# A hybrid mLSTM and forgetting-attention layer on eight cores: six start-up loads move from ahead of the head/tail branch to behind it

### What is the reference?

```python
def rmsnorm(x, w):
    xf = x.astype(jnp.float32)
    y = xf * lax.rsqrt(jnp.mean(xf * xf, axis=-1, keepdims=True) + EPS)
    return (y * w.astype(jnp.float32)).astype(x.dtype)

# x (4, 4096, 1024) float32, w_in (1024, 8216)
h = rmsnorm(x, norm_mix_pre[l])
proj = h @ w_in[l]
(q_m, k_m, v_m, i_m, f_m, o_m, q_f, k_f, v_f, f_f, g_a, g_b) = jnp.split(proj, offsets, axis=-1)
h_a = mlstm_chunkwise(q_m, k_m, v_m, log_i, log_f)      # then per-head norm, output gate
h_b = forgetting_attention(q_f, k_f, v_f, log_fg)
merged = sigmoid(g_a + b_gate_a) * (h_a @ w_branch_a) + sigmoid(g_b + b_gate_b) * (h_b @ w_branch_b)
x = x + rmsnorm(merged @ w_out[l], norm_mix_post[l])
x = x + rmsnorm(conv_ffn(rmsnorm(x, norm_ffn_pre[l])), norm_ffn_post[l])
```

### What was edited?

The six loads behind the first three leave the common function `first_sp` and become the first statements of `mem_sp`, which both programs call behind the conditional. Their order, buffers, sizes and semaphores stay as they were. Nothing changes for the other engines.

```diff
@@ first_sp
         load_x(e, 0)
         e.dma_start(out=wpre_bc.ap, in_=vec["norm_mix_pre"].partition_broadcast(P)).then_inc(*wpre_ld.inc(0))
         e.dma_start(out=cst0.ap, in_=cst0_d[:, :]).then_inc(*cst0_ld.inc(0))
+
+    first_at = [x.lo for x in (xin0[0], wpre_bc, cst0)]
+
+    def mem_sp(e):
+        def scaled(b):
+            if b in hf.LOAD_AT:
+                load_w(e, hf.LOAD_AT[b])
+            if b >= (5 if head else 8):
+                load_x(e, b + 4)
+
         load_x(e, 1)
         load_w(e, 0)
         load_x(e, 2)
         load_x(e, 3)
         load_x(e, 4)
         load_w(e, 1)
-
-    first_at = [x.lo for x in xin0[:5] + [wst[0], wst[1], wpre_bc, cst0]]
-
-    def mem_sp(e):
-        def scaled(b):
-            ...
         if head:
             for j in range(2, 12):
                 load_w(e, j)
```

### What did one profiled run look like?

How to read it: one execution, slowest core, us unless ns; L and a number is a source line. 1 busy time by engine, 2 the same in 40 slices (tenths; PEclk the granted TensorE clock), 3 DMA queues, 4 the chain that set the end, 5 groups by cost and what they waited for, 6 DMA issues and landing times.

```text
span 1571.2 us, 35111 instructions; the slowest of 8 cores (1567.9 to 1571.2 us)
## 1 busy us (share of the span) xinstructions
PE 1513.2 (96%) x12084; PEld 931.9 (59%) x12084; DVE 682.4 (43%) x1386; ACT 976.0 (62%) x1919; POOL 368.3 (23%) x495
## 2 busy tenths in 40 slices
PE   4889999999999999999999999999998999999998
PEld 2445555557777777777777765555544544455463
DVE  4666445452222222222222222322277858649493
ACT  4675557566888888888888884222266536436262
POOL 1010002010101111111111013323274334334343
PEclk9999999999999999999999999999998999999999
DMA  9652005001515362525232316222176644346361
GB/s 293 211 184 71 18 18 68 21 22 24 68 34 67 52 92 51 74 49 61 48 54 49 83 29 151 86 89 108 57 224 242 235 120 155 104 144 202 112 191 41
DMA packets 106150, 157.21 MB, mean 100 GB/s; under 512 B 73328, under 2 KB 75632, under 8 KB 102384
## 3 DMA queue, kind: packets, MB, share of 16 engines
q1 hardware_dynamic: 75616, 129.07, 26.8%
q0 software_dynamic: 30208, 25.69, 11.6%
q10 hardware_dynamic: 144, 0.10, 0.0%
HBM read 159.04 MB, written 27.79 MB: 119 GB/s over the span
## 4 chain that ended last, share of the span: by engine, by line
PE 86%; ACT 4%; issue 3%; DVE 3%; DMA 2%; POOL 1%; SPq 0%; DVEq 0%; ACTq 0%; POOLq 0%
PE psum L2036 15%; PE psum L1726 11%; PE psum L473 10%; PE psum L1483 10%; PE psum L1459 10%; PE psum L1445 9%; PE psum L2056 8%; PE psum L1439 7%; PE psum L503 3%; ACT arena L1562 2%; DMA arena<-x 1%; PE psum L1831 1%; PE psum L438 1%; PE psum L573 1%; DVE arena L1020 1%
## 5 line engine op out<-in xcount | busy, mean ns | idle before, releaser
L1562 ACT ACTIVATE arena<-psum,arena 128x384 bf16<-128x384 f32 (+4 forms) x872 | 506.3, 593 | 85.8 <-PE psum L1459 54.6
L1483 PE MATMUL psum<-arena 128*128 128x129 bf16 x2856 | 304.8, 220 | 0.3 <-POOL arena L1659 0.2
L1459 PE MATMUL psum<-arena 128*128 128x384 bf16 (+4 forms) x872 | 288.5, 331 | 3.8 <-ACT arena L1562 3.2
L1570 DVE CAST arena<-psum 128x512 bf16<-128x512 f32 (+3 forms) x170 | 106.0, 624 | 409.0 <-PE psum L1445 251.8
L1483 PEld LDWEIGHTS psum<-arena 128*128 128x128 bf16 x2856 | 218.8, 98 | 86.3 <-issue 0.9
L2036 PE MATMUL psum<-arena 128*128 128x384 bf16 (+2 forms) x1408 | 253.8, 344 | 8.7 <-DVE arena L1890 3.5
L1445 PE MATMUL psum<-arena 128*128 128x512 bf16 (+3 forms) x832 | 238.6, 350 | 0.0
L2151 DVE SCALAR_TENSOR_TENSOR arena<-psum,arena 128x383 f32<-128x383 f32 (+2 forms) x352 | 219.0, 646 | 43.0 <-POOL arena L2220 15.3
L2036 PEld LDWEIGHTS psum<-arena 128*128 128x128 bf16 x1408 | 138.9, 99 | 123.5 <-issue 15.6
L473 PE MATMUL psum<-arena 128*128 128x512 bf16 x880 | 204.4, 383 | 3.6 <-ACT arena L712 2.0
L1726 PE MATMUL psum<-arena 128*128 128x416 bf16 (+1 forms) x984 | 174.4, 340 | 0.5 <-POOL arena L1623 0.5
(11 more groups left out here) (149 smaller groups left out, 1416.9 us busy)
## 6 DMA issues: line engine op xcount, KB each, us to landing
arena<-wup_scr SPq DMA_DIRECT2D x88, 512.0 KB, 4.2
arena<-x SPq DMA_DIRECT2D x34, 512.0 KB, 4.3
arena<-w_merge SPq DMA_DIRECT2D x32, 512.0 KB, 5.7
arena<-w_mem SPq DMA_DIRECT2D x12, 1024.0 KB, 8.8
wup_scr<-w_up POOLq DMA_DIRECT2D x11, 1024.0 KB, 9.1
arena<-w_fox POOLq DMA_DIRECT2D x24, 256.0 KB, 10.0
arena<-x SPq DMA_DIRECT2D x6, 1024.0 KB, 8.3
out<-arena SPq DMA_DIRECT2D x12, 512.0 KB, 2.8
```

Source lines behind the costliest of these rows:

```text
L1459: e.matmul(bank(lgb)[:, 0:a.hi - a.c0], lhsT=kT[s_].ap[:, a.j * P:(a.j + 1) * P], rhs=qT[s_].ap[:, eb0 * P + a.c0:eb0 * P + a.hi], start=T ...
L1483: ins = e.matmul(bank(acc[i // 2])[:, (i % 2) * 129:(i % 2) * 129 + 129], lhsT=pt.ap[:, i * P:(i + 1) * P], rhs=vx[s_].ap[:, a.j, :], star ...
L1562: e.activation(out=pT[n % 6].ap[:, a.c0:a.hi], in_=bank(LG[n % 2])[:, 0:a.hi - a.c0], func=AF.Exp, scale=QSCALE, bias=bias_c.ap[:, n % NSH ...
L1570: e.tensor_copy(out=o_, in_=i_).then_inc(*prj_dve.inc(pc.m))
```

### How long did it take before?

| | before |
|---|---|
| time, median of 3 | 1573.65 us |
| profiled execution: time, span of its slowest core (core 3, a tail core) | 1572.8 us, 1571.2 us |
| spans of the head cores 0, 2, 4, 6 | 1567.9, 1569.7, 1569.2, 1570.5 us |
| spans of the tail cores 1, 3, 5, 7 | 1570.2, 1571.2, 1569.4, 1570.0 us |
| PE busy, share of the span | 1513.2 us, 96% |
| chain that ended last, share of PE | 86% |
| core 3, first packets of the instruction queues | between 9 and 10 us |
| first instruction of POOL behind the conditional, cores 1, 3, 5, 7 | 11.85, 11.64, 10.91, 13.00 us |
| first load of SP behind the conditional, cores 1, 3, 5, 7 | 20.69, 18.70, 19.91, 22.43 us |

### Did it help?

The kernel needs nearly the same time, 0.42% more.

The changed kernel takes 1579.49 us (median of 7 executions) against 1573.91 us in the executions beside it: ratio 1.0042, 95% interval 1.0031 to 1.0053. It is slower by 0.42%, which is 6.6 us; the two medians lie 5.6 us apart. Some executions ran in a slower state, in which the cores of a die show a lower clock; ratios and medians of spans leave them out.

The account below looks back on a forecast made before the run. PE was taken to bound the whole kernel, with tail cores waiting for loads in the first 25 us. The weight landing unchanged near 22.2 us, the terms summed to 0 to 1 us: 1574.2 us, range 1571.2 to 1580.3 us.

Parts of the forecast that it names:

- no change: Whole kernel: time within 0.2% of before, chance 0.63.
- PE waits for the second weight half at the start, and a later weight makes a later end: Tail cores, first 25 us: the cast idles until the weight lands at 22.22 us; nearly all added delay reaches the end.
- Most of the delay behind the branch is queueing behind the loads: SP's branch on tail cores: most of the 11.4 us gap is queueing; with 1.1 MB ahead the fetch takes 3 us.
- SP issues again on a tail core near 8.5 us: Tail cores, behind SP's branch: past the condition at 5.5 us plus 3 us of fetch, data flowing from about 10.5.
- 4 MB at 342 GB/s, 11.7 us: Tail cores, six moved loads: transfer takes 11.7 us from about 10.5, so the weight lands near 22.2 us, as before.
- The strongest way to the slower side: Tail cores: fetch costs 11.4 us whatever the load, weight lands 5.3 us late, about 1579.5 us; slower by over 0.2%: 0.27.
- The other engines start some 4 us earlier on tail cores: Tail cores, behind the branch: other engines start some 4 us earlier, a gain mostly hidden by the weight's landing.
- SP of a head core past the branch by 5.5 us, head cores within 1 us: Head cores, start: the branch falls through, SP passes by about 5.5 us while three loads run; times stay within 1 us.

### Why was the prediction wrong?

It held "no change" for the likeliest case, at 1574.2 us, and gave a chance of 0.27 to "slower by over 0.2%". The kernel became slower by 0.42%, to 1579.49 us, inside the stated range but near its upper end.

**Main cause.** SP, the engine that issues the loads, now issues the first of the six moved ones (its fourth load) on tail cores at 9.2 to 10.5 us instead of 2.45, since reading the core's number and fetching the tail program stand ahead of it. The DMA engines run dry: on core 3, a tail core, 2 GB/s between 8 and 12 us, where 348 had flowed. The second weight half, last of the six loads, is cast 5.3 us later on average (27.46 against 22.20 us over the four tail cores), PE waits 5.9 to 6.1 us for it, and PE is 96% busy over the whole span, so little gives it back: the medians of the tail spans rise by about 6 us. What shows it is a kernel with all nine loads ahead of the branch, the six only started at 9.5 to 10.5 us: its tail cores lost 5.3 us. The branch itself is not needed for the loss. Nor are the later loads: with these held back until the weight had landed, the changed kernel's tail cores lost the same 6 us. A weaker sign is the changed kernel with SP's two programs swapped in memory: on one tail core SP was through at 4.6 us and the weight was cast at 22.35 us, as before the change, but there the neighbouring core loaded late too, and this one moved 401 GB/s.

Point by point:

- *PE waits for the second weight half at the start, and a later weight makes a later end.* Right. The cast waited 5.43 us for the weight on core 3, PE 6.09 us for the cast. PE of the four tail cores was 4.2 to 6.8 us later near 165 us, and the spans of these executions were longer by 2.7 to 6.8 us.
- *Most of the delay behind the branch is queueing behind the loads.* Right in direction. With only three loads ahead, the gap of SP between two loads fell from 11.4 to 8.1 us on core 3 and from 14.0 to 7.7 us on core 1; the fetch alone fell on core 1 from 7.3 us (branch at 13.4, next load at 20.69) to 2.7 us. But what it saved had been hidden under 4 MB of running loads before, and what was left of it now stood in front of them. The Trainium skill, page "Runtime: NRT & Kernel Launch", section "Instruction fetch mechanics", says that a taken branch to code outside the sequencer's two-page window must fetch the page by DMA before it goes on; the trace agrees, with 2.7 to 3.8 us on the tail cores and under 0.2 us on the head cores, which fall through. The estimate of 3 us for this fetch was right.
- *SP issues again on a tail core near 8.5 us: the first term that failed.* It was put together from 3.1 us for the condition, read off POOL on a head core, and 3 us for the fetch. On SP the read of the number took 4.7 us on cores 1 and 5, 4.1 on core 3 and 2.7 on core 7, and with the fetch the next load was issued at 9.18 to 10.48 us. SP's own read was in the trace of before, at 5.5 us on core 3 with the loads running, and was not looked at.
- *4 MB at 342 GB/s, 11.7 us: the term that was most wrong.* From about 13 us, when data flowed again on core 3, to the cast at 27.6 us it took 14.6 us. The six loads are 4.19 MB (four of 524 KB, two of 1049 KB), which makes 12.3 us even at that rate, and the core moved 322 GB/s up to 20 us and 300 after it, not the 342 of a stretch of before. The whole miss on core 3, 27.6 against 22.2 us, is 2.0 us of SP's arrival, 0.5 us until data flowed and 2.9 us of transfer. The later loads are not the reason: held back until the weight had landed, they left the cast at 27.55 us on core 3. Nor was the neighbouring core the new thing, as it moved 307 to 382 GB/s in the stretches from 10 to 20 us before the change too; what lowered the rate stays open.
- *The strongest way to the slower side.* It had the code fetch at 11.4 us whatever the traffic, SP back at 13.8 us, the weight at 27.5 us and the time at 1579.5 us. Weight and time came out so, but the way there was another: SP was back 3.3 to 4.6 us earlier, and the lower rate made up for it. That the numbers agree is luck.
- *The other engines start some 4 us earlier on tail cores.* Too much. The first instruction of POOL behind the conditional came at 9.4 to 10.4 us instead of 10.9 to 13.0, that is 1.3 to 3.5 us earlier, and as expected the late weight hid it.
- *SP of a head core past the branch by 5.5 us, head cores within 1 us.* SP's fourth load came at 7.6 to 7.9 us there. PE's first matmul stayed within 0.5 us on three head cores and came 3.1 us later on core 6, but the spans fell by some 3 us. That did not matter for the result, as the tail cores end last.

The error behind all of it: the forecast weighed how much shorter the fetch would get, and took the landing of the last load from a chain of estimates whose sum came out at the very 22.2 us of before. The gap in the traffic gives the size without them: on core 3 the queues were dry from about 8 to 13 us, some 5 us, and the last load came 5.4 us later.

### What carries over to other kernels?

Where the start of a kernel is bound by transfers, issue whatever addresses allow ahead of a branch, even though the traffic makes the branch itself dearer: on one tail core 14.0 us of branch hidden under running loads cost less than 7.7 us that ran into dry queues. Judge such a change by the time at which the queues run empty and by the landing of the last load that PE needs, not by how soon the engines arrive. A rate read from one stretch of the trace is no bound for another: one core had 342 GB/s before the change, 300 to 322 after it with its neighbour loading in both, and 401 with the neighbour late.

### What did the runs show that was not expected?

The read of the core's number is neither cheap nor steady: from 1.9 us (core 3 with the tail program first) to 8.4 us (core 1 with the number read first), both with only three loads ahead. It moves the start of everything behind it on SP. Together with the start of the neighbouring core it moved the cast of the weight by up to 5 us between tail cores of one execution.

The rate of a core's loads depends on who else loads. In the stretch 10 to 12 us after the change core 2 moved 432 GB/s while its neighbour, core 3, moved nothing. The fall does not come at once (between 14 and 17 us they had 406 and 381), but from 17 to 29 us core 2 had 270 to 328 GB/s and core 3 264 to 324. With the two programs of SP swapped, so that the head cores jump, core 3 was ahead and had 394 GB/s between 8 and 12 us against 2 on core 2. Here is the stretch of the changed kernel, core 2, then core 3:

```profile
10.00:12.00 2.00, 1.01 (x8) 0.78 (x8) 0.87 (x3) 0.35 (x1) 0.00 (x0) 1.00 1.10 432
```

```profile
10.00:12.00 2.00, 0.00 (x0) 0.00 (x0) 0.47 (x2) 1.02 (x1) 1.62 (x7) 1.00 0.00 0
```

The Trainium skill, page "DMA: Bandwidth & Descriptors", section "Bandwidth", states that with both cores of an HBM domain streaming each gets roughly half of it, about 358 GB/s. The trace agrees that a core alone has more, and from 17 us on it lies below that share; that gap no run here explains.

The head cores ended about 3 us earlier in every kernel whose tail cores were late by 5 us or more. Part of it, in the profiled executions, is PE's clock: in the stretch 1020 to 1050 us cores 0, 2 and 6 were granted a mean of 0.94 before the change, that is some of it at 1.2 instead of 2.4 GHz, and 1.00 after it. Six hundredths of 30 us are 1.8 us of work. Core 4 had 1.00 in both, and its span fell by 1.1 us, those of the other three by 1.9 to 4.4 us. What ties it to the tail cores was not tried.
